# Two token norms: squares summed by one-column products on TensorE, root and reciprocal on 528 numbers, the result spread by the identity

## The chip, the cores and the metric

The kernel runs on all 8 cores of one Trainium2 chip, as eight copies of one program that do not talk to each other: every core receives the whole window of tokens that its own 64 tokens can look back on, and computes 64 rows of the output. The metric is the device time of the slowest core in microseconds. The time before is 719.78 us, the median of three runs (719.17 to 720.16).

A core has TensorE (PE, matrix products into the accumulator memory PSUM), VectorE (DVE), ScalarE (ACT), GpSimd (POOL) and SyncE (SP), which here only issues DMAs. Each engine runs its own list of instructions in order and waits on semaphores for the others.

## The reference

The block is one decoder layer: a feed-forward network with half weight, a mixing part of two branches (gated linear attention and top-k sparse attention), and a second feed-forward network. Every part begins with a norm of each token over its 1024 features:

```python
def rmsnorm(x, g):
    x32 = x.astype(jnp.float32)
    y = x32 * lax.rsqrt(jnp.mean(x32 * x32, axis=-1, keepdims=True) + EPS)
    return (y * g.astype(jnp.float32)).astype(x.dtype)

h = h + 0.5 * swiglu(rmsnorm(h, norm_ffn1[l]), ffn1_w_gate[l], ffn1_w_up[l], ffn1_w_down[l])
u = rmsnorm(h, norm_mix[l])
(gq, gk, gv, gr, glr, dq, dk_, dv_, iq, ik, iw, ga, gb) = split_in(u @ w_in[l])
y_a = gla_mixer(gq, gk, gv, gr, glr, gla_w_lr[l], gla_b_lr[l], gla_norm[l])
y_b = dsa_mixer(dq, dk_, dv_, iq, ik, iw, rel_bias)
merged = jax.nn.sigmoid(ga) * (y_a @ w_up_a[l]) + jax.nn.sigmoid(gb) * (y_b @ w_up_b[l])
h = h + merged @ w_out[l]
h = h + 0.5 * swiglu(rmsnorm(h, norm_ffn2[l]), ffn2_w_gate[l], ffn2_w_up[l], ffn2_w_down[l])
```

The change is about the first two norms, over all 528 tokens of the window (16 meta tokens and 512 others): the one ahead of the first feed-forward network and the one ahead of the mixing part.

## The kernel before

**Layout and stages.** The hidden state lies transposed, `hT`: 128 partitions of features, eight tiles `m` of 528 tokens (number 0 to 7). A norm is linear per token apart from its factor `rstd`, so the products run on x times the gain, and `rstd` is multiplied in when a result leaves PSUM. Precision is kept by splitting: every weight tile and x are written as a high part and a low remainder, and three products (high by high, low x, low weight) are added up (`chunk_mm`, L725 to L743). Each of them is two instructions of 264 tokens, so one feature step `k` is six instructions and a tile of eight steps 48, which the trace shows as 24 pairs.

Weight tiles come in one stream `g` = 0 to 96: pairs of gate and up tiles and down tiles of the first network, then `misc` (g = 92) and four `gk` tiles of the mixing part. For each, SyncE loads `raw` (three buffers), ScalarE rounds the high part (`hi`, L465 to L470), GpSimd subtracts for the low part (`lo`, L409 to L413), and TensorE multiplies. x is split by ScalarE (`gained`, L472, high part `xh`) and VectorE (`x_low`, L1187, low part `xl`). Everything behind the stream works with weights that are loaded into ring buffers as TensorE frees them.

**First norm, in the prelude.** After 14 warm-up products on a constant (L776), TensorE takes the first half of tile 0, of tile 1, then the second halves, step by step as the low parts of x come. The squares of x are made by GpSimd (tiles 0 to 3, L421) and ScalarE (4 to 7, L479), VectorE adds the eight into `ssum` (L1192 to L1201), and TensorE multiplies `ssum` by a matrix of 1/1024, which sums over the partitions and leaves the same row in all of them (`norm_sum`, L745 to L749). ScalarE takes the root of the 528-wide result (L501), VectorE the reciprocal, again 528 wide, into `rstd` (L1205). The first result that needs it is tile 0's, in `normed` (L1211). Tile 3 needs PSUM banks that this frees.

**Second norm.** The last eight down tiles (g = 84 to 91) finish one tile of `hT` each; ScalarE then makes its high part and its square, VectorE its low part and the addition (L1252 to L1256). TensorE runs the misc tile as the low parts come, then `norm_sum(1)` (L822), then two `gk` tiles. ScalarE issues four DMAs for the attention's bias strips (L533 to L535) ahead of the root. With `rstd` VectorE writes the normed x, `u` (L1264, L1268); TensorE needs it from `gate_z` and the `iq` product on (L848 to L852).

**Order.** Nothing is scheduled: each engine's list is written out by hand, and buffers, PSUM banks and semaphores set what waits. The program is one block per engine inside `build`.

## Time and profile before

| | |
|---|---|
| time, median of 3 runs | 719.78 us (719.17 to 720.16) |
| the profiled execution's own time | 718.96 us |
| its slowest core's span | 717.1 us (the eight cores: 707.6 to 717.1) |
| TensorE busy | 681.2 us, 95% of the span |
| VectorE, ScalarE, GpSimd busy | 281.4, 206.6, 201.1 us |
| granted TensorE clock, mean of the slowest core | 0.982 |
| DMA | 123.42 MB, mean 172 GB/s |

The span runs from the first to the last instruction of the slowest core (core 4); all rows are of that core. Times in the rows are microseconds from the start of the span. A row of the timeline gives the start, the time that the merged instructions cover, the engine (PEld is TensorE's weight load, which runs beside its products), the line of the kernel, what it writes and reads, and how many there are; the bracket gives the idle time before it and what ended that. PEclk is the granted share of TensorE's full clock of 2.4 GHz: 1.00 or 0.50 in a stretch that does not straddle a change.

### The profile page before, as it was taken

The page shows a single profiled execution, that of the slowest core. Times are in us where ns is not written, and L with a number is a line of the kernel's source. Part 1 is how long each engine was busy: PE and PEld are TensorE (multiplying, and loading weights), DVE is VectorE, ACT ScalarE, POOL GpSimd, SP SyncE. Part 2 cuts the span into 40 slices and gives each one's busy share as a digit, 9 for nine tenths or more (in the row PEclk, how much of TensorE's full clock was granted, in tenths as well). Part 3 has the DMA queues.
Part 4 walks back from the last instruction along what each step waited for, and adds up shares of the span by engine and source line. Part 5 has one row for each costly group of instructions (what it writes and reads, how often), then busy time and mean ns, then how long its engine had stood idle before and what let it go on. Part 6 is the DMA issues. An engine that isn't in the chain of part 4 may idle for free. (4 is left out here: it accounts for less than half of the span.)

```text
span 717.1 us, 11231 instructions; the slowest of 8 cores (707.6 to 717.1 us)
## 1 busy us (share of the span) xinstructions
PE 681.2 (95%) x4955; PEld 570.3 (80%) x4955; DVE 281.4 (39%) x345; ACT 206.6 (29%) x314; POOL 201.1 (28%) x140
## 2 busy tenths in 40 slices
PE   5699999999999999999999989989999999999875
PEld 4699999899999999999999988835666844753343
DVE  3863263265326423543354776294523000011101
ACT  4332322222222222222222634217635320111010
POOL 2532633543364245424542442010080000000000
PEclk8989999999999999999999999999999999999989
DMA  8233833842552233213421322456981798699992
GB/s 237 72 108 88 278 106 82 277 142 74 165 188 74 59 99 128 72 57 104 143 64 45 108 106 110 164 225 202 320 317 57 299 327 314 216 322 330 328 353 123
DMA packets 24503, 123.42 MB, mean 172 GB/s; under 512 B 2864, under 2 KB 5680, under 8 KB 19976
## 3 DMA queue, kind: packets, MB, share of 16 engines
q1 hardware_dynamic: 23344, 121.14, 51.4%
q10 hardware_dynamic: 1112, 1.57, 0.7%
q8 instruction: 39, 0.64, 0.4%
q14 instruction: 8, 0.07, 0.0%
HBM read 122.42 MB, written 0.28 MB: 171 GB/s over the span
## 5 line engine op out<-in xcount | busy, mean ns | idle before, releaser
L412 POOL TENSOR_TENSOR wl<-raw,wh 128x1024 fp32r<-128x1024 f32 (+2 forms) x96 | 175.3, 1829 | 263.5 <-ACT wh L470 263.5
L740 PE MATMUL pb<-xh,wh 128*128 128x264 f32 x784 | 163.3, 290 | 12.7 <-DVE xl L1189 10.9
L740 PE MATMUL pb<-xl,wh 128*128 128x264 f32 x784 | 161.6, 288 | 0.0
L740 PE MATMUL pb<-xh,wl 128*128 128x264 f32 x784 | 161.3, 287 | 0.0
L470 ACT ACTIVATE wh<-raw 128x1024 fp32r<-128x1024 f32 (+2 forms) x97 | 80.6, 831 | 263.5 <-PE pb L740 241.6
L740 PEld LDWEIGHTS pb<-xh,wh 128*128 128x128 f32 x784 | 124.0, 191 | 16.0 <-issue 7.9
L740 PEld LDWEIGHTS pb<-xl,wh 128*128 128x128 f32 x784 | 123.3, 191 | 0.0
L740 PEld LDWEIGHTS pb<-xh,wl 128*128 128x128 f32 x784 | 123.2, 191 | 0.0
L740 PE MATMUL pb<-ah,wh 128*128 128x264 f32 x352 | 71.8, 285 | 0.0
L740 PE MATMUL pb<-ah,wl 128*128 128x264 f32 x352 | 71.6, 285 | 0.0
L740 PE MATMUL pb<-al,wh 128*128 128x264 f32 x352 | 71.6, 285 | 0.0
L1250 DVE SCALAR_TENSOR_TENSOR hT<-pb,hT 128x528 f32<-128x528 f32 x48 | 33.6, 707 | 71.8 <-PE pb L740 71.8
L740 PEld LDWEIGHTS pb<-ah,wh 128*128 128x128 f32 x352 | 54.8, 188 | 0.2
L740 PEld LDWEIGHTS pb<-al,wh 128*128 128x128 f32 x352 | 54.6, 188 | 0.0
L740 PEld LDWEIGHTS pb<-ah,wl 128*128 128x128 f32 x352 | 54.5, 188 | 0.0
L1229 DVE TENSOR_TENSOR g<-zg,sg 128x528 f32<-128x528 f32 x22 | 42.9, 1951 | 18.9 <-ACT sg L520 18.9
L999 PE MATMUL pb<-pT,utok 128*128 128x256 f32 (+1 forms) x128 | 43.6, 485 | 0.0
L1238 DVE TENSOR_TENSOR al<-actf,ah 128x528 fp32r<-128x528 f32 x22 | 35.7, 1623 | 19.3 <-ACT ah L524 19.3
L1211 DVE TENSOR_TENSOR zg<-pb,rstd 128x528 f32<-128x528 f32 x22 | 15.6, 708 | 63.2 <-PE pb L740 63.1
L999 PEld LDWEIGHTS pb<-pT,utok 128*128 128x128 f32 x128 | 23.7, 190 | 14.5 <-issue 12.7
L762 PE MATMUL pb<-ring,u 128*64 128x512 f32 (+1 forms) x176 | 32.5, 519 | 1.9 <-DMA ring<-in_w_own 1.9
L979 PE MATMUL pb<-u,qkT 128*128 128x264 f32 x128 | 29.6, 388 | 0.0
(251 smaller groups left out, 613.1 us busy)
## 6 DMA issues: line engine op xcount, KB each, us to landing
ring<-in_w_own SPq DMA_DIRECT2D x20, 2048.0 KB, 12.5
raw<-in_w_up SPq DMA_DIRECT2D x44, 512.0 KB, 3.8
ring<-in_w_own SPq DMA_DIRECT2D x20, 512.0 KB, 5.4
raw<-in_w_down SPq DMA_DIRECT2D x32, 256.0 KB, 2.7
late_gla<-in_w_own SPq DMA_DIRECT2D x3, 2048.0 KB, 16.3
late_bias<-in_w_own SPq DMA_DIRECT2D x3, 2048.0 KB, 19.3
late_rows<-in_w_own SPq DMA_DIRECT2D x3, 2048.0 KB, 21.0
ring<-in_w_own SPq DMA_DIRECT2D x3, 1536.0 KB, 24.5
```

The source lines that it names most:

```text
L412: pool.tensor_tensor(wl[:, g % SPLIT, 0:cols], raw[:, g % RAW, 0:cols], f(wh[:, g % SPLIT, 0:cols]), ALU.subtract).then_inc(s["w_lo"], 1)
L470: act.activation(wh[:, g % SPLIT, 0:cols], raw[:, g % RAW, 0:cols], ACT.Copy).then_inc(s["w_hi"], 1)
L740: mm = pe.matmul(pb[:, b + i, 0:HALF], w, x[:, k, i * HALF:(i + 1) * HALF], start=k == 0 and n == 0, stop=k == kts - 1 and n == 2)
L762: mm = pe.matmul(pb[g * OWN:(g + 1) * OWN, bank, 0:n], x(k0 + k), ring_at(name)[:, c:c + n], start=k0 + k == 0, stop=k0 + k == KT - 1)
L979: mm = pe.matmul(pb[:, 2 * (t % 2) + i, 0:HALF], qkT[:, k, t * P:(t + 1) * P], u[:, k, i * HALF:(i + 1) * HALF], start=k == 0, stop=k == K ...
L999: mm = pe.matmul(pb[:, bank, 0:n_out], utok[0:n, c - 1, m * P:(m + 1) * P], pT[0:n, c - 1, cols], start=False, stop=c == len(CHUNKS) - 1)
L1211: dve.tensor_tensor(two(dst), wide(PAIR[g]), two(rstd[:, :]), ALU.mult).then_inc(s["evac"], 1)
L1229: dve.tensor_tensor(g2[:, :], zg[:, :], sg[:, :], ALU.mult).then_inc(s["gated"], 1)
L1238: dve.tensor_tensor(al[:, k, :], actf[:, :], f(ah[:, k, :]), ALU.subtract).then_inc(s["act_lo"], 1)
L1250: dve.scalar_tensor_tensor(out=two(hT[:, m, :]), in0=wide(PAIR[g]), scalar=0.5, in1=two(hT[:, m, :]), op0=ALU.mult, op1=ALU.add).then_inc( ...
```

## The change

Per token 1024 squares have to be added and the factor be known to all partitions. After the change:

- ScalarE makes all eight squares of each norm, into eight buffers (`sq` and five that are free then, `rstd` the last).
- TensorE adds them up: for each of the 8 feature tiles and each of 6 spans of 88 tokens, the squares are the weights (128 partitions, 88 columns) and one column of 1/1024 is streamed, into column i of an 88x6 block of PSUM. A first product with zeros opens the block. So token 88 i + p stands at partition p, column i.
- ScalarE takes the root, VectorE the reciprocal, of 88x6 numbers.
- TensorE spreads them: six products with a column of the reciprocals, broadcast to 128 weight columns, and the identity as what is streamed, into 528 columns of PSUM; ScalarE copies these to `rstd`. They stand after five feature steps of tile 2, and after three of the first `gk` tile.
- GpSimd has no work in the prelude: VectorE makes the low parts of weight tiles 0 to 2.
- Loads in another order: the second quarter of x ahead of raw tile 1; the identity on SyncE's queue behind raw tile 2. The bias strips are issued after the index scores. 22 warm-up products instead of 14; their matrix is half ones over 1024, half zeros.

```diff
-WARMUP = 14
-CONSTS = 4
+WARMUP = 22
+CONSTS = 5
+SPAN, SPANS, ZEROS = 88, NT // 88, 64
...
-        nmax = put("nmax", [P, TILES])
-        rowsum = put("rowsum", [P, TILES])
+        few = [put(f"few{i}", [P, 8]) for i in range(2)]
+        rms_few, rstd_few = (x[0:SPAN, 0:SPANS] for x in few)
+        nmax, rowsum = (x[:, 0:TILES] for x in few)
...
-        ssum = put("ssum", [P, NT])
-        sq = [put(f"sq{i}", [P, NT]) for i in range(2)]
+        sq = [put(f"sq{i}", [P, NT]) for i in range(3)] + [zg, sg, g2, actf, rstd]
...
-                if n == 0:
+                if n == 1:
                     stream(1)
             for g in range(2, RAW):
                 stream(g)
-            for t, name in ((admit, "admit"), (stack, "stack"), (masks, "lvlmask"), (wlr, "w_lr")):
+            for t, name in ((ident, "ident"), (admit, "admit"), (stack, "stack"), (masks, "lvlmask"), (wlr, "w_lr")):
...
-            pool.memset(mean[:, :], 1.0 / D).then_inc(s["ones_ok"], 1)
-            pool.wait_ge(s["w_lo"], 1)
-            lo(1)
-            for m in range(KT // 2):
-                if m % 2 == 0:
-                    pool.wait_ge(h_in[m // 2], 16)
-                pool.tensor_tensor(sq_of(0, m)[:, :], hT[:, m, :], hT[:, m, :], ALU.mult).then_inc(s["squared_p"], 1)
-            for g in range(2, G_END):
+            pool.memset(mean[:, 0:ZEROS], 1.0 / D).then_inc(s["ones_ok"], 1)
+            pool.memset(mean[:, ZEROS:P], 0.0).then_inc(s["ones_ok"], 1)
+            pool.wait_ge(s["w_lo"], SPLIT)
+            for g in range(SPLIT, G_END):
                 lo(g)
...
+            def mean_root(n):
+
+                act.activation(rms2[:, :], eps[:, :], ACT.Sqrt)
+                act.wait_ge(s["ss_sum"], n + 1)
+                act.activation(rms_few, pb[0:SPAN, 4, 0:SPANS], ACT.Sqrt, bias=eps[0:SPAN, :]).then_inc(s["rms_ok"], 1)
+
+            def spread_rstd(n):
+
+                act.wait_ge(s["spread"], n + 1)
+                act.activation(two(rstd[:, :]), wide(4), ACT.Copy).then_inc(s["rstd_ok"], 1)
...
-                if m == 1:
+                if m == 3:
                     hi(1)
-            for m in range(KT // 2, KT):
-                square(0, m)
-                if m == KT // 2:
-                    hi(2)
+                elif m in (5, 7):
+                    square(m // 2 - 2)
+            square(2)
+            hi(2)
+            for m in range(3, KT):
+                square(m)
             hi(SPLIT)
             act.wait_ge(s["eps_ok"], 1)
-            act.activation(rms2[:, :], eps[:, :], ACT.Sqrt)
-            act.wait_ge(s["ss_sum"], 1)
-            root(two(sq[0][:, :]), wide(4), s["rms_ok"])
+            mean_root(0)
+            act.activation(frms[:, :], eps[:, :], ACT.Sigmoid)
+            spread_rstd(0)
...
             act.wait_ge(s["act_lo"], FT)
-            act.wait_ge(s["line_st"], 16)
-            for t in range(TILES):
-                act.dma_start(strip[:, t, :], bass.AP(bias_line, t * (AH // TILES) * LINE + OWN - 1,
-                                                      [[LINE, AH // TILES], [-1, OWN], [1, NT]])).then_inc(s["strip_in"], 16)
-            act.activation(rms2[:, :], eps[:, :], ACT.Sqrt)
-            act.wait_ge(s["ss_sum"], 2)
-            root(two(sq[0][:, :]), wide(4), s["rms_ok"])
+            mean_root(1)
+            spread_rstd(1)
...
             def norm_sum(n):
-                pe.wait_ge(s["ss_acc"], KT * (n + 1))
-                for i in range(2):
-                    mm = pe.matmul(pb[:, 4 + i, 0:HALF], mean[:, :], ssum[:, i * HALF:(i + 1) * HALF], start=True, stop=True)
+
+                for m in range(KT):
+                    pe.wait_ge(s["squared"], KT * n + m + 1)
+                    if m == 0:
+                        pe.matmul(pb[0:SPAN, 4, 0:SPANS], mean[:, 0:SPAN], mean[:, ZEROS:ZEROS + SPANS], start=True, stop=False)
+                    for i in range(SPANS):
+                        mm = pe.matmul(pb[0:SPAN, 4, i:i + 1], sq[m][:, i * SPAN:(i + 1) * SPAN], mean[:, 0:1],
+                                       start=False, stop=(m, i) == (KT - 1, SPANS - 1))
                 mm.then_inc(s["ss_sum"], 1)
+
+            def spread(n):
+
+                if n == 0:
+                    pe.wait_ge(s["consts2"], 16 * CONSTS)
+                pe.wait_ge(s["few_ok"], n + 1)
+                for i in range(SPANS):
+                    o = i % 3 * SPAN
+                    mm = pe.matmul(pb[:, 4 + i // 3, o:o + SPAN], rstd_few[:, i:i + 1].to_broadcast([SPAN, P]),
+                                   ident[0:SPAN, 0:SPAN], start=True, stop=True)
+                mm.then_inc(s["spread"], 1)
...
+                elif g == 2:
+                    chunk_mm(2, KT, xh, xl, None, range(0, 5))
+                    spread(0)
+                    chunk_mm(2, KT, xh, xl, None, range(5, KT))
...
-            chunk_mm(G_MISC + 1, KT, xh, xl)
+            chunk_mm(G_MISC + 1, KT, xh, xl, None, range(0, 3))
+            spread(1)
+            chunk_mm(G_MISC + 1, KT, xh, xl, None, range(3, KT))
...
-                dve.reciprocal(rstd[:, :], sq[0][:, :]).then_inc(s["rstd_ok"], 1)
+                dve.reciprocal(rstd_few, rms_few).then_inc(s["few_ok"], 1)
                 dve.wait_ge(s["rstd_ok"], n + 1)
...
+            lo(0)
+            dve.wait_ge(s["vecs_in"], 16)
             for m in range(KT):
                 x_low(m, V_FFN1, 0)
-            for m in range(KT):
-                add_square(0, m)
+                if m == 3:
+                    lo(1)
+            lo(2)
             inv_rms(0)
```

How TensorE's list changes at the first norm. Before, between the last products of tile 1 and the first of tile 2 (`xh`, `xl` and `wh`, `wl` are the high and low parts of x and of the weights) stand two products of the summed squares:

```order
L740 MATMUL pb<-xh,wh 128x264 x2
L740 MATMUL pb<-xl,wh 128x264 x2
L740 MATMUL pb<-xh,wl 128x264 x2
L748 MATMUL pb<-ssum,mean 128x264 x2
L740 MATMUL pb<-xh,wh 128x264 x2
L740 MATMUL pb<-xl,wh 128x264 x2
L740 MATMUL pb<-xh,wl 128x264 x2
```

After, at the same place, 49 products of the squares themselves, one buffer after the other:

```order
L741 MATMUL pb<-xh,wl 128x264 x2
L751 MATMUL pb<-mean 88x6
L753 MATMUL pb<-mean,sq_87 88x1 x6
L753 MATMUL pb<-mean,sq_88 88x1 x6
L753 MATMUL pb<-mean,sq_89 88x1 x6
L753 MATMUL pb<-mean,zg 88x1 x6
L753 MATMUL pb<-mean,sg 88x1 x6
L753 MATMUL pb<-mean,g_85 88x1 x6
L753 MATMUL pb<-mean,actf 88x1 x6
L753 MATMUL pb<-mean,rstd 88x1 x6
L741 MATMUL pb<-xh,wh 128x264 x2
```

The same rows stand at the second norm, between the misc tile and the first `gk` tile; the spread (L764, `128x88 x6`) follows five feature steps later here and three there.

ScalarE's list in the prelude before: the high parts of x (`xh`), the rounding of weight tiles (`wh`), and four squares (into `g_85`, `actf` and two `sq` buffers):

```order
L470 ACTIVATE wh<-raw 128x1024
L473 ACTIVATE xh<-hT,vecs 128x528 x2
L470 ACTIVATE wh<-raw 128x1024
L473 ACTIVATE xh<-hT,vecs 128x528 x6
L479 ACTIVATE g_85<-hT 128x528
L470 ACTIVATE wh<-raw 128x1024
L479 ACTIVATE actf<-hT 128x528
L479 ACTIVATE sq_88<-hT 128x528
L479 ACTIVATE sq_89<-hT 128x528
L470 ACTIVATE wh<-raw 128x1024
```

After, up to the rounding of tile 2:

```order
L462 ACTIVATE wh<-raw 128x1024
L465 ACTIVATE xh<-hT,vecs 128x528 x4
L462 ACTIVATE wh<-raw 128x1024
L465 ACTIVATE xh<-hT,vecs 128x528 x2
L469 ACTIVATE sq_87<-hT 128x528
L465 ACTIVATE xh<-hT,vecs 128x528 x2
L469 ACTIVATE sq_88<-hT 128x528
L469 ACTIVATE sq_89<-hT 128x528
L462 ACTIVATE wh<-raw 128x1024
```

The rounding of tile 1 now comes after four parts of x instead of two, three squares stand ahead of tile 2's rounding, and five more follow it.

## Rows read from the trace of the kernel before

**Rows 1.** The page: TensorE's busy time, and the chain of waits by engine.
```profile
PE 681.2 (95%) x4955; PEld 570.3 (80%) x4955; DVE 281.4 (39%) x345; ACT 206.6 (29%) x314; POOL 201.1 (28%) x140
...
PE 29%; DMA 7%; ACT 1%; DVE 1%; issue 0%; DVEq 0%
```

**Rows 2.** Timeline of TensorE, first norm: start, us, what, [idle before <-releaser].
```profile
25.45 0.51 PE L740 MATMUL pb<-xh,wh 128*128 128x264 f32 x2 [1.13 <-DVE xl L1189]
25.80 0.40 PE L740 MATMUL pb<-xl,wh 128*128 128x264 f32 x2
...
28.97 0.40 PE L740 MATMUL pb<-xh,wl 128*128 128x264 f32 x2
33.69 2.13 PE L748 MATMUL pb<-ssum,mean 128*128 128x264 f32 x4 [4.32 <-DVE ssum L1201]
...
43.23 0.41 PE L740 MATMUL pb<-xh,wh 128*128 128x264 f32 x2
```

**Rows 3.** Timeline of VectorE and GpSimd in the prelude.
```profile
7.77 1.23 DVE L1215 TENSOR_TENSOR wl<-raw,wh 128x1024 fp32r<-128x1024 f32 x1 [6.91 <-ACT wh L470]
11.77 1.45 DVE L1189 SCALAR_TENSOR_TENSOR xl<-hT,vecs,xh 128x528 fp32r<-128x528 f32 x2 [2.77 <-ACT xh L473]
...
13.69 2.37 POOL L412 TENSOR_TENSOR wl<-raw,wh 128x1024 fp32r<-128x1024 f32 x1 [12.76 <-ACT wh L470]
...
14.53 10.86 DVE L1189 SCALAR_TENSOR_TENSOR xl<-hT,vecs,xh 128x528 fp32r<-128x528 f32 x6 [1.31 <-ACT xh L473]
```

**Rows 4.** Busy time by stretch: us, each engine's, PEclk, DMA share, GB/s.
```profile
29.40:32.70 3.30, 0.00 (x0) 0.00 (x0) 3.09 (x3) 0.29 (x2) 1.23 (x1) 1.00 0.00 0
32.80:39.50 6.70, 5.81 (x22) 5.40 (x23) 3.64 (x3) 1.98 (x2) 0.00 (x0) 0.50 0.00 0
...
425.30:428.60 3.30, 3.30 (x15) 3.10 (x14) 0.00 (x0) 0.00 (x0) 0.00 (x0) 0.50 0.13 47
...
497.20:501.90 4.70, 4.70 (x42) 4.15 (x40) 0.00 (x0) 4.54 (x10) 0.00 (x0) 1.00 1.02 321
645.50:646.50 1.00, 1.00 (x36) 0.97 (x34) 0.00 (x0) 0.00 (x0) 0.00 (x0) 1.00 1.08 393
```

**Rows 5.** Timeline of TensorE, second norm and the gates behind it.
```profile
424.00 0.52 PE L740 MATMUL pb<-xh,wh 128*128 128x264 f32 x2 [2.09 <-DVE xl L1189]
...
438.77 0.41 PE L740 MATMUL pb<-xh,wl 128*128 128x264 f32 x2
...
443.87 0.51 PE L817 MATMUL pb<-mz,wz 48*128 48x264 f32 x2 [0.28 <-ACT zb L542]
```

**Rows 6.** Timeline of VectorE, second norm.
```profile
421.09 2.86 DVE L1189 SCALAR_TENSOR_TENSOR xl<-hT,vecs,xh 128x528 fp32r<-128x528 f32 x1
...
432.46 3.45 DVE L1205 RECIPROCAL rstd<-sq 128x528 f32<-128x528 f32 x1 [7.30 <-ACT sq L483]
```

**Rows 7.** Timeline of ScalarE in the prelude.
```profile
12.49 1.06 ACT L470 ACTIVATE wh<-raw 128x1024 fp32r<-128x1024 f32 x1 [0.21 <-DMA raw<-in_w_up]
13.77 1.36 ACT L473 ACTIVATE xh<-hT,vecs 128x528 fp32r<-128x528 f32 x2 [0.22 <-DMA hT<-in_xT]
15.88 1.36 ACT L473 ACTIVATE xh<-hT,vecs 128x528 fp32r<-128x528 f32 x2 [0.75 <-DMA hT<-in_xT]
17.52 1.36 ACT L473 ACTIVATE xh<-hT,vecs 128x528 fp32r<-128x528 f32 x2 [0.28 <-DMA hT<-in_xT]
18.78 0.63 ACT L479 ACTIVATE g<-hT 128x528 f32<-128x528 f32 x1
```

**Rows 8.** One-column products, their weight loads: timeline, and min/median/max of one (ns).
```profile
645.53 0.96 PEld L1150 LDWEIGHTS pb<-mean,h2s 128*64 128x64 f32 x30 [0.29 <-issue]
...
L1150 PEld LDWEIGHTS pb<-mean,h2s x32: 137/138/138, 645.1 to 646.4; 128*64 128x64 f32 x32
...
712.12 0.30 PEld L1178 LDWEIGHTS pb<-fsq,stack 128*128 128x128 f32 x2 [0.66 <-ACT fa L717]
...
L1178 PEld LDWEIGHTS pb<-fsq,stack x4: 186/188/189, 712.1 to 713.1; 128*128 128x128 f32 x4
```

More of the change, by code:

```diff
@@ L316, in ring_at @@
             return late[s_][:, :] if s_ in late else ring[:, s_, :]
-        names = """consts consts2 biases w_hi w_lo w_used evac x_hi x_lo squared squared_p ss_acc ss_sum rms_ok
+        names = """vecs_in consts2 biases w_hi w_lo w_used evac x_hi x_lo squared ss_sum rms_ok few_ok spread
             rstd_ok eps_ok lvl_cast ones_ok anew zh_ok wz_ok mz_ok ukeep_ok um_ok prm_ok ul_ok prm_in pl_ok gnorm_in
@@ L461, in _ @@
         def _(act):
-            act.dma_start(vecs[:, :], io["vecs"]).then_inc(s["consts"], 16)
-            act.dma_start(ident[:, :], io["ident"]).then_inc(s["consts"], 16)
+            act.dma_start(vecs[:, :], io["vecs"]).then_inc(s["vecs_in"], 16)
             def hi(g):
@@ L474, in gained, with square @@
                    .then_inc(s["x_hi"], 1)
[L476 to L479 removed]
+            def square(m):
+                act.activation(sq[m][:, :], hT[:, m, :], ACT.Square).then_inc(s["squared"], 1)
             def root(out, mean_square, then):
                 act.activation(out, mean_square, ACT.Sqrt, bias=eps[:, :]).then_inc(then, 1)
+            def mean_root(n):
[5 more added lines that the diff above has]
+                act.activation(two(rstd[:, :]), wide(4), ACT.Copy).then_inc(s["rstd_ok"], 1)
             hi(0)
[L486 removed]
+            act.wait_ge(s["vecs_in"], 16)
             for m in range(KT):
@@ L566, in _ @@
                 act.activation(two(t1[n % 2][:, :]), wide(4 + 2 * (n % 2)), ACT.Relu).then_inc(s["s_relu"], 1)
+            for t in range(TILES):
+                act.dma_start(strip[:, t, :], bass.AP(bias_line, t * (AH // TILES) * LINE + OWN - 1,
+                                                      [[LINE, AH // TILES], [-1, OWN], [1, NT]])).then_inc(s["strip_in"], 16)
             act.wait_ge(s["gqt_mm"], 1)
@@ L1190, in x_low @@
                                          op0=ALU.mult, op1=ALU.subtract).then_inc(s["x_lo"], 1)
-            def add_square(n, m):
-                if n == 0 and m < KT // 2:
-                    dve.wait_ge(s["squared_p"], m + 1)
-                else:
-                    dve.wait_ge(s["squared"], KT // 2 * n + m + 1 if n else m - KT // 2 + 1)
-                if m == 0:
-                    dve.tensor_copy(ssum[:, :], sq_of(n, 0)[:, :]).then_inc(s["ss_acc"], 1)
-                else:
-                    dve.wait_ge(s["ss_acc"], KT * n + m)
-                    dve.tensor_tensor(ssum[:, :], ssum[:, :], sq_of(n, m)[:, :], ALU.add).then_inc(s["ss_acc"], 1)
             def inv_rms(n):
                 dve.wait_ge(s["rms_ok"], n + 1)
-                dve.reciprocal(rstd[:, :], sq[0][:, :]).then_inc(s["rstd_ok"], 1)
+                dve.reciprocal(rstd_few, rms_few).then_inc(s["few_ok"], 1)
                 dve.wait_ge(s["rstd_ok"], n + 1)
@@ L1213, in _, with lo @@
             dve.memset(eps[:, :], EPS).then_inc(s["eps_ok"], 1)
-            dve.wait_ge(s["w_hi"], 1)
-            dve.tensor_tensor(wl[:, 0, :], raw[:, 0, :], f(wh[:, 0, :]), ALU.subtract).then_inc(s["w_lo"], 1)
-            dve.wait_ge(s["consts"], 32)
+            def lo(g):
+                dve.wait_ge(s["w_hi"], g + 1)
+                dve.tensor_tensor(wl[:, g, :], raw[:, g, :], f(wh[:, g, :]), ALU.subtract).then_inc(s["w_lo"], 1)
+            lo(0)
+            dve.wait_ge(s["vecs_in"], 16)
             for m in range(KT):
                 x_low(m, V_FFN1, 0)
-            for m in range(KT):
-                add_square(0, m)
+                if m == 3:
+                    lo(1)
+            lo(2)
             inv_rms(0)
```

13 lines of the change are left out of this document (2 added, 11 removed).

## The prediction

> **What bounds the kernel now.** I read the list of cores, the page's slices and chain of waits, then the timeline where the norms stand. TensorE is busy for 95% of the span, and the named pieces of the chain are mostly its own products, with loads that its products start by freeing a buffer [rows 1]. From 40 to 430 us it has no idle slice. So what it loses before 43 us or around 425 us is lost at the end, and later loads move with it.
>
> *Prelude.* A pair of products takes (28.97 - 25.80) / 13 = 0.244 us, a weight tile (24 pairs) 5.9 us; tiles 0 to 2 have run when tile 3 starts at 43.23 [rows 2]. What is late is VectorE: two low halves of x alone take 1.45 us, the next six 10.86, beside GpSimd's splits and squares [rows 3]. TensorE gets the last of them at 25.45. Then VectorE adds up eight squares, TensorE idles 4.32 us before the sum at 33.69 [rows 2], and its granted clock is 0.50 (1.2 of 2.4 GHz) from 32.8 to 39.5 [rows 4].
>
> *Second norm.* The last low half takes 2.86 us, behind an addition of squares and beside a split [rows 6]; TensorE waits 2.09 us for it, and the clock is 0.50 from 425.3 to 428.6 [rows 4, 5]. The two tiles behind the sum end at 438.77 + 0.24 = 439.0. ScalarE's root stands behind four DMA issues, and VectorE waits 7.30 us for it [rows 6]; but TensorE has tiles to do meanwhile and loses 0.28 afterwards [rows 5].
>
> **Prelude, part by part.** The squares leave GpSimd and the additions leave VectorE, which takes splits 0 to 2 at 1.23 us each where GpSimd needs 2.37 [rows 3]. Two loads change places: raw tile 1 was there at 12.49, the next three pieces of x (two tiles each) at 13.77, 15.88 and 17.52 [rows 7]. Now x 2 and 3 come near 12.5 and raw tile 1 near 13.8; ScalarE rounds it until 14.9, VectorE splits it until 16.2. x 4 and 5 are rounded from 15.88 to 17.2, one square (0.63) goes between, x 6 and 7 end at 19.2, and their low halves (0.73 each) at 20.0. TensorE does tile 0's first half before 16.8 (partly at half clock, as now), tile 1's first half by 19.5, the two second halves by 25.4, and waits for none: the low half that it got at 25.45 is over five early. The last square ends at 24.4 (a rounding of 1.06 and six squares behind 19.8). So the sum starts at 25.4 instead of 33.69. The eight more warm-up products end before tile 0 can start: nothing. GpSimd's next split, tile 3's, is ready by 28 (a rounding of 1.06 and 2.37 behind the last square) and wanted at 35 at the earliest: nothing. The constant ident, moved from ScalarE's queue to SyncE's behind the first loads, is needed only by the spread.
>
> **The sum on TensorE.** Per norm there are 1 + 48 products, and an fp32 product is two passes (two products gave the x4 at 33.69): 98 passes, each with its own load of 88 weight columns and one streamed column. The trace has this form in two sizes [rows 8]. With 64 columns, both halves of the array side by side, 30 loads took 0.96 us; less 0.14 for one, 14 steps of 58.7 ns. With 128 columns two loads took 0.30; less 0.19, 109 ns. On the line between, 88 columns make 58.7 + 24/64 x 50 = 78 ns, and 98 passes 7.6 us. Bounds: 30 ns a pass if loads overlap as those of the two halves do (2.9 us), and 109 ns, the 128-column form (10.7 us). I take 78, both rows being the same operation. The spread adds 12 passes with 128 weight columns: 12 x 109 ns = 1.3 us. Neither can cost less than nothing, since both stand in TensorE's own order.
>
> The new waits: ScalarE waits for the sum and for the spread, with the rounding of tile 4 queued behind; that is wanted 5.9 us after tile 3 starts, and rounding and split need 1.06 + 2.37 = 3.4. Root, reciprocal and the way between the engines hide under five and three k-steps (3.7 and 2.2 us). The copy to rstd (a 528-wide one, 0.63 like a square) and the first normed tile fit into the 2.2 us that tile 2 still has; without that cover some 0.5 us would show before tile 3.
>
> **The clock in the sum decides.** The level halved 3.4 us after an idle stretch began (idle from 29.4, 0.50 at 32.8; idle from 421.9, 0.50 at 425.3). It was whole 5.9 us after work resumed the first time and 3.4 us after the fall the second [rows 4, 5]. In 4.7 us of 128-column transposes, and around the 64-column form, it stays at 1.00 [rows 4]. No row has seven microseconds of one-column products. Between two loads such a product streams one column where a tile product streams 264, so I count the stretch as nearer to idle than to work.
>
> The Trainium skill (TensorE: Matmul & The Clock Gate, Part 4: PE-mode transpose) says that transposes do not count as busy like other products and do not bring on the full clock; the transposes here ran at 1.00 to the end, so the trace does not bear it out. By the page one-column products would be no better and the result were the forecast; by the row, taken for all short products, it were rival 1.
>
> If the level falls 3.4 us into the sum, 44 passes are done; 54 at twice 78 ns add 4.2 us, and 4.6 us of tile work at half level (3.4 to 5.9 in the rows) lose 2.3. Sum and tail then cost 14.1 us instead of 7.6.
>
> **Second norm.** Without the addition ahead of it, the last low half (0.73) can be done before TensorE wants it at 421.9; the 2.09 idle goes, and the fall of the clock behind it. If GpSimd's split still catches it, up to 2.1 comes back. The sum starts at 421.9 + 3 x 0.244 = 422.6. The strip issues move behind the index scores; there they could hold up one of the loads that TensorE waits for; I take nothing, and keep 1 us of it in the range. rstd comes some 6 us earlier against the tiles, which is worth the 0.28.
>
> **The total, against the profiled execution (718.96 us; the median, 719.78, lies 0.8 above).** Prelude: 25.4 + 14.1 + 5.9 + 1.3 = 46.7 against 43.23, +3.5. Second norm: 422.6 + 14.1 + 1.3 + 11.8 = 449.8 against 439.0, less 0.3, +10.5. Together +14.0: 733.0, on the median's scale 733.8. I say 733.
>
> **Rivals.**
> 1. The clock stays whole. For it: weight loads keep the engine occupied, and the 64-column form kept 1.00; but that was 1 us between full products. Prelude 25.4 + 7.6 + 5.9 + 1.3 = 40.2, -3.0; second norm 443.3, +4.3 - 0.3. Total +1.0: 720.8. What the prelude wins is spent at the second norm, where there was little idle time to win.
> 2. The passes are cheap: 30 ns, a sum 2.9 us, and the clock holds. Prelude 35.5, -7.7; second norm 438.6, -0.4 - 0.3. Total -8.4: 711; with a late fall of the clock 714. From about 60 ns a pass and a whole clock on it is faster. For it: the time per record of the 64-column form. Against it: that form uses the two halves of the array in turn, these 88 columns one place. The Trainium skill (same page, Back-to-back issue gap) gives a floor of about 25 ns between products of up to 64 streamed columns, by which a sum were 98 x 25 = 2.5 us; the 128-column rows show 109, so here the load, not the floor, would set the pace.
> 3. A pass takes 109 ns and the clock falls: 31 passes in 3.4 us, 67 at 218 = 14.6, 2.3 of tail: 20.3 a norm, 6.2 more than forecast at each, 746.
>
> **Chances.** Forecast 0.68, its own range 727 to 740 (73 to 90 ns a pass, a tail of 3.4 to 5.9 us); rival 1 0.14; rival 2 0.10; rival 3 0.08. About 0.2% (1.4 us: 718.3 to 721.2) is what a measurement of this kernel can tell from no change, and rival 1 lies at that bound: 0.10 of it same, 0.04 slower. So faster 0.10, same 0.10, slower 0.80. The range goes from the lower edge of rival 1, 718, to 742, between the forecast's own range and rival 3.
>
> **What would show it.** After: 96 records of L753 a norm and their loads 78 ns apart; granted clock 0.50 inside and behind both sums; the first one-column product near 25.4 and 422.6, with no wait for a low half just before; tile 3 starting near 46.7; GpSimd without a split until 25. The prediction is wrong if the clock stands at 1.00 through a sum, if loads are 40 ns apart or less, or if the sum starts well after 25.4 because squares or landings came late.

## The result

The changed kernel takes 741.34 us (median of 4 runs, 740.65 to 744.88) where the kernel before takes 719.47, so the medians differ by 21.9 us; the ratio to the time before is 1.0328, 95% interval 1.0291 to 1.0364. Some executions of a kernel fall into a slower state, in which the cores of one die show a lower granted clock, and the times given here are medians of the other runs. The forecast was 733, a loss of 14, and 741 lies above the 727 to 740 that it gave its own account. Its direction and most of its terms hold; some 8 us are missing, and they are not in the sums.

In the profiled execution core 6 is the slowest (738.9 us). Its page, against [rows 1]:

```profile
PE 708.2 (96%) x5183; PEld 598.5 (81%) x5183; DVE 255.7 (35%) x331; ACT 208.9 (28%) x321; POOL 189.4 (26%) x135
...
PE   7999999999999999999999999958999999999966
...
PEclk9789999999999999999999959988999999999998
...
DMA  8123834733631243115212402462992889699993
```

VectorE and GpSimd have 26 and 12 us less to do, TensorE is busy 27 us longer, with one-column products and at a lower clock. In its busy line there is a hole, the 5 in the slice from 480 to 499 us, and the clock has dents in the second and third slice, where the first sum is, in the slice from 425, where the second is, and at the hole.

Cores differ by some us in when their first loads land, and this profile is of another core than the one before. So this table gives, for each landmark on TensorE, the median over the eight cores of its start, read from every core's timeline (us):

| landmark | before | after | difference |
|---|---|---|---|
| first weight tile | 12.0 | 10.7 | -1.3 |
| first product of the first norm's sum | 32.8 | 23.4 | -9.4 |
| bias line's products, behind tile 5 | 59.2 | 61.3 | +2.1 |
| first product of the second norm's sum | 421.3 | 421.5 | +0.2 |
| index weights, behind the two `gk` tiles | 434.2 | 448.5 | +14.3 |
| transposes of `gq` | 471.6 | 483.6 | +12.0 |
| first product of the keys | 480.7 | 505.1 | +24.4 |
| first product of the last weights | 678.8 | 701.5 | +22.7 |
| end of the span | 714.6 | 735.3 | +20.7 |

Down to the index weights the loss is the forecast's 14. Then 12.4 us come between the transposes of `gq` and the keys, in a stretch of which the prediction had said that it costs nothing, and behind the keys 3.6 come back (1.8 by means over the cores in place of medians).

**The first sum**, TensorE on core 6 (answers [rows 2]; columns: start, us, what):

```profile
23.71 0.25 PE L751 MATMUL pb<-mean 128*88 128x6 f32 x2
23.82 2.96 PE L753 MATMUL pb<-mean,sq 128*88 128x1 f32 x36
26.64 1.30 PE L753 MATMUL pb<-mean,zg 128*88 128x1 f32 x12
27.80 1.90 PE L753 MATMUL pb<-mean,sg 128*88 128x1 f32 x12
...
33.08 1.90 PE L753 MATMUL pb<-mean,rstd 128*88 128x1 f32 x12
34.84 0.79 PE L741 MATMUL pb<-xh,wh 128*128 128x264 f32 x2
...
40.70 0.54 PE L741 MATMUL pb<-xl,wh 128*128 128x264 f32 x2
...
41.32 1.47 PE L764 MATMUL pb<-ident,few 88*128 88x88 f32 x12
```

No row has a bracket: TensorE does not wait here. 36 passes lie 26.64 - 23.82 = 2.82 us apart from start to start, 78 ns each; from 27.4 on twelve take 1.76 us (from the row at 27.80 to the next, left out, at 29.56), 147 ns each. The busy time by stretch shows why (columns: us, busy us and instructions of TensorE, its weight loads, VectorE, ScalarE and GpSimd, granted clock, DMA share, GB/s; answers [rows 4]):

```profile
23.70:27.20 3.50, 3.50 (x48) 3.50 (x46) 0.00 (x0) 1.80 (x3) 2.34 (x1) 1.00 0.00 0
27.40:40.90 13.50, 13.50 (x80) 13.50 (x80) 0.19 (x1) 1.75 (x3) 0.00 (x0) 0.50 0.00 1
...
422.00:426.60 4.60, 4.60 (x57) 4.60 (x55) 0.91 (x2) 0.00 (x0) 0.00 (x0) 1.00 0.00 0
426.80:443.70 16.90, 16.90 (x96) 16.90 (x96) 1.97 (x4) 2.26 (x4) 0.79 (x1) 0.50 0.00 1
```

Engine and weight loads are busy without a gap, and yet the clock goes to 0.50 on this core some 3.5 us after the first one-column product, in both sums. On the eight cores it is 2.9 to 5.3 us, and the level stays at 0.50 for 10 to 17 us.

VectorE and GpSimd in this prelude (answers [rows 3]): four low halves in 2.81 us, 0.70 each, where two took 1.45 and the next six 10.86, and no split on GpSimd until 24.16:

```profile
10.48 2.81 DVE L1212 SCALAR_TENSOR_TENSOR xl<-hT,vecs,xh 128x528 fp32r<-128x528 f32 x4 [2.00 <-ACT xh L465]
...
24.16 2.34 POOL L409 TENSOR_TENSOR wl<-raw,wh 128x1024 fp32r<-128x1024 f32 x1 [23.18 <-ACT wh L462]
```

**The hole**, TensorE and ScalarE on core 6 (ACTq is ScalarE's queue, here the time that a transfer's issue holds it):

```profile
500.71 1.11 PE L771 MATMUL pb<-ident,dqtok 128*128 128x128 f32 x4 [9.68 <-ACT dqtok L574]
```

```profile
473.16 10.64 ACTq L566 DMA_DIRECT2D strip<-bias_line  x4
487.48 0.38 ACT L569 ACTIVATE qo<-pb 128x256 f32<-128x256 f32 x1 [13.72 <-PE pb L771]
487.55 12.46 ACTq L573 DMA_DIRECT2D gnorm<-in_gnorm  x1
500.06 0.60 ACT L574 ACTIVATE dqtok<-pb 128x512 f32<-128x512 f32 x1 [12.19 <-issue]
```

TensorE needs transposes of dqtok, ScalarE's copy to it takes 0.60 us, and in front of the copy stands the issue of a load that nobody needs yet, gnorm, for 12.46 us. The change had put the issues of the four strips just ahead of it. On all eight cores that issue stands 12.5 to 14.7 us, where before the change it takes 0.36 to 0.37 (the kernel before, core 4):

```profile
475.10 0.36 ACTq L572 DMA_DIRECT2D gnorm<-in_gnorm  x1
475.51 0.60 ACT L573 ACTIVATE dqtok<-pb 128x512 f32<-128x512 f32 x1
```

The wait on TensorE is 9.7 to 11.9 us after the change, and around its end the clock is 0.50 for 10 us or more (core 6 again):

```profile
491.00:494.90 3.90, 0.03 (x2) 0.00 (x0) 3.73 (x9) 0.00 (x0) 0.00 (x0) 1.00 0.96 350
495.00:505.10 10.10, 4.39 (x12) 1.72 (x14) 8.85 (x18) 1.77 (x6) 0.00 (x0) 0.50 0.35 138
```

The first of these rows shows something more: while ScalarE waits, the transfers run at 350 GB/s. The next loads of `w_own` are on the way too, and may be late themselves. Whether the stuck issue or those loads cost the 12 us is what the first experiments ask.

### The profile page after: what moved, and what is told of

Its sections match the earlier page's. It is cut to its first block, busy times and chain, and to the rows that moved or that the text cites. A ratio compares the mean times of both kernels' runs of the same rounds, so it can differ in the third digit from the quotient of the medians.

```text
span 738.9 us, 11661 instructions; the slowest of 8 cores (730.2 to 738.9 us)
## 1 busy us (share of the span) xinstructions
PE 708.2 (96%) x5183; PEld 598.5 (81%) x5183; DVE 255.7 (35%) x331; ACT 208.9 (28%) x321; POOL 189.4 (26%) x135
## 4 chain that ended last, share of the span: by engine, by line
PE 90%; DMA 6%; ACT 2%; ACTq 1%; DVE 1%; issue 0%; SPq 0%; DVEq 0%
PE pb L741 57%; PE pb L779 8%; PE pb L1022 5%; DMA late_rows<-in_w_own 5%; PE pb L1002 4%; PE pb L753 3%; PE pb L1107 2%; PE pb L1192 1%; DMA raw<-in_w_up 1%; ACTq L573 1%; PE pb L923 1%; PE pb L1042 1%; PE pb L1084 1%; PE pb L1149 1%; PE pb L771 1%; PE pb L950 1%
## 5 line engine op out<-in xcount | busy, mean ns | idle before, releaser
L409 POOL TENSOR_TENSOR wl<-raw,wh 128x1024 fp32r<-128x1024 f32 (+2 forms) x94 | 169.5, 1806 | 289.4 <-ACT wh L462 289.3
L1223 DVE TENSOR_TENSOR zg<-pb,rstd 128x528 f32<-128x528 f32 x22 | 15.6, 707 | 67.3 <-PE pb L741 59.3
L1022 PEld LDWEIGHTS pb<-pT,utok 128*128 128x128 f32 x128 | 23.7, 190 | 14.5 <-issue 12.7
L779 PE MATMUL pb<-ring,u 128*64 128x512 f32 (+1 forms) x176 | 34.2, 539 | 0.0
```

Source lines behind the costliest of these rows:

```text
L409: pool.tensor_tensor(wl[:, g % SPLIT, 0:cols], raw[:, g % RAW, 0:cols], f(wh[:, g % SPLIT, 0:cols]), ALU.subtract).then_inc(s["w_lo"], 1)
L779: mm = pe.matmul(pb[g * OWN:(g + 1) * OWN, bank, 0:n], x(k0 + k), ring_at(name)[:, c:c + n], start=k0 + k == 0, stop=k0 + k == KT - 1)
L1022: mm = pe.matmul(pb[:, bank, 0:n_out], utok[0:n, c - 1, m * P:(m + 1) * P], pT[0:n, c - 1, cols], start=False, stop=c == len(CHUNKS) - 1)
L1223: dve.tensor_tensor(two(dst), wide(PAIR[g]), two(rstd[:, :]), ALU.mult).then_inc(s["evac"], 1)
```

## Experiments

The theory after the result, called theory 1 in the expectations below: the one-column sums cost what the prediction said, and the missing 8 us are the strips, which fill ScalarE's queue and delay gnorm's issue and with it dqtok. The rival to its second half: the strips' traffic holds up the loads of `w_own`, whoever waits for what.

**gnorm on another queue** (run gnorm_pool).

```diff
@@ GpSimd
             pool.wait_ge(s["w_used"], G_END)
+            pool.dma_start(gnorm[:, :], io["gnorm"]).then_inc(s["gnorm_in"], 16)
@@ ScalarE
             act.wait_ge(*ring_free("dq1"))
-            act.wait_ge(s["w_used"], G_END)
-            act.dma_start(gnorm[:, :], io["gnorm"]).then_inc(s["gnorm_in"], 16)
             act.activation(dqtok[:, :], pb[:, 6, :], ACT.Copy, scale=DH ** -0.5).then_inc(s["dq_ev"], 1)
```

> The changed kernel, with one load moved: that of gnorm is issued from GpSimd's queue instead of ScalarE's. In the trace of the changed kernel the issue of gnorm stands 12.46 us on ScalarE's queue (487.55 to 500.01), behind four strip issues that take 10.64 us, and the copy to dqtok, for which TensorE then waits 9.68 us on that core, stands behind it. Theory 1 (the issue blocks ScalarE): the wait shrinks to about 1 us, the clock does not fall behind it, and the stretch from the transposes of gq to the keys' products goes from 21.5 back to about 9 us, as before the change; of the 12.4 us the last loads take back 1 to 2, so 730 to 732. Rival (the strips' transfers hold up the loads of w_own, whoever issues gnorm): the wait stays near 10 us and the time at 741.

Measured: 736.89 us, ratio 1.0255 (1.0202 to 1.0309), 4.5 us less than the changed kernel, between what the two sides had said; the intervals of the two kernels overlap, so the traces have to decide. Both sides are partly right. The copy to dqtok comes close behind qo, and the wait for it is gone; TensorE now waits one step later, for a load (core 4), and against theory 1 the clock still falls there, for 3.4 to 6.8 us:

```profile
488.89 0.66 PE L770 MATMUL pb<-ident,dqtok 128*128 128x128 f32 x4
493.45 5.18 PE L778 MATMUL pb<-ring,u 128*64 128x512 f32 x16 [3.90 <-DMA ring<-in_w_own]
```

Waits from the transposes of gq to the keys go from 10.7 (median of the cores) to 3.9, before the change 1.1. The stretch itself goes from 21.5 to 13.5 us, before 9.1. So of 12.4 us the stuck issue has 8.0, and 4.4 are left (by means over the cores 6.6 and 5.1). What is left is a late load: the 2 MB of `w_own` issued 3.3 us ahead of the transposes of `gq` take 9.0 us from issue to landing before the change and 11.8 here (medians). In the run strips_spread below, with the strips issued elsewhere, they take 8.9.

**The strips alone** (run strips_only): the kernel before, with its four strip issues moved behind the index scores as the change has them.

```diff
@@ ScalarE, ahead of the second norm's root
-            act.wait_ge(s["line_st"], 16)
-            for t in range(TILES):
-                act.dma_start(strip[:, t, :], ...).then_inc(s["strip_in"], 16)
@@ ScalarE, behind the index scores
+            act.wait_ge(s["line_st"], 16)
+            for t in range(TILES):
+                act.dma_start(strip[:, t, :], ...).then_inc(s["strip_in"], 16)
             act.wait_ge(s["gqt_mm"], 1)
```

> The kernel before, with one part of the change: the four strip loads are issued behind the index scores. Theory 1: the issue of gnorm then finds the queue full here too, TensorE waits some 10 us for the copy to dqtok, and the time is 729 to 732; the root of the second norm, freed of the issues ahead of it, comes earlier, which is worth 0.3 us at most. Rival (the wait needs what else is late in the changed kernel): within 2 us of before, 718 to 722.

Measured: 728.78 us, 9 more than the kernel before (719.77) and just under theory 1's range. The three runs lie far apart (721.92, 728.78, 730.66), and the traced one is the first of them, at the top of the rival's range, so here too the trace has to tell. It is not what theory 1 says: gnorm's issue is stuck on three cores only, for 6.4 to 7.7 us, and takes 0.36 us on five; TensorE waits 3.2 to 5.6 us on every core, on those three for dqtok and on the other five for the load. The order strips, then gnorm, is that of the changed kernel, and so is the time between them: 14.4 us from the first strip's issue to gnorm's, on every core of both. What else differs on this queue? One thing only: the change had moved the load of ident from ScalarE to SyncE.

**ident back, and ident moved alone** (runs ident_back and strips_and_ident).

```diff
@@ ident_back: the changed kernel
             act.dma_start(vecs[:, :], io["vecs"]).then_inc(s["vecs_in"], 16)
+            act.dma_start(ident[:, :], io["ident"]).then_inc(s["vecs_in"], 16)
...
-            for t, name in ((ident, "ident"), (admit, "admit"), (stack, "stack"), (masks, "lvlmask"), (wlr, "w_lr")):
+            for t, name in ((admit, "admit"), (stack, "stack"), (masks, "lvlmask"), (wlr, "w_lr")):
@@ strips_and_ident: the run strips_only
-            act.dma_start(ident[:, :], io["ident"]).then_inc(s["consts"], 16)
...
-            for t, name in ((admit, "admit"), (stack, "stack"), (masks, "lvlmask"), (wlr, "w_lr")):
+            for t, name in ((ident, "ident"), (admit, "admit"), (stack, "stack"), (masks, "lvlmask"), (wlr, "w_lr")):
```

> The changed kernel with one edit: the load of ident is issued from ScalarE's queue again, as before the change, ahead of everything else. In the changed kernel gnorm's issue stands 12.5 to 14.7 us on all eight cores; in the run strips_only, with the same order of strips and gnorm, 6.4 to 7.7 us on three cores and 0.36 us on five. The one other difference on that queue is the load of ident. Theory 1 (where in the queue's store of transfers the strips fall decides whether gnorm finds room): with ident back the issue stands 6 to 8 us on some cores and 0.36 on the others, and the time falls to 734 to 738. Rival (ident has nothing to do with it, the load of the transfers at that time has): 12 to 15 us on all cores and about 741, as in the changed kernel.

> The run strips_only (the kernel before with the strips behind the index scores) with one edit more: ident is loaded from SyncE's queue, as the change does. Theory 1 (the place in the queue's store): gnorm's issue stands 12 to 15 us on all cores, as in the changed kernel, and the time is 731 to 735. Rival: as strips_only, three cores with 6 to 8 us, 722 to 731.

Measured: ident_back 738.36 us (1.0238, 1.0161 to 1.0315), gnorm's issue 5.6 to 6.6 us on three cores and 0.36 on five. strips_and_ident 729.93 us (1.0121, 1.0045 to 1.0197), the issue 8.5 to 15.6 us on all eight. By these times, two runs each, the first is 0.4 us above its theory's range and the second 1 us below it, in its rival's range and hardly above strips_only. The median of the eight cores' spans is steadier than the slowest core: 731.2 in both runs of ident_back against 735.0 to 736.5 in the changed kernel, 725.0 in both runs of strips_and_ident against 718.1 to 719.9 in strips_only. In the traces both show what theory 1 says, long issues on three cores or on all. Core 4 of the two:

```profile
472.37 10.26 ACTq L567 DMA_DIRECT2D strip<-bias_line  x4
486.75 0.36 ACTq L574 DMA_DIRECT2D gnorm<-in_gnorm  x1
```

```profile
458.01 10.62 ACTq L564 DMA_DIRECT2D strip<-bias_line  x4
472.38 14.08 ACTq L571 DMA_DIRECT2D gnorm<-in_gnorm  x1
...
487.16 1.12 PE L753 MATMUL pb<-ident,dqtok 128*128 128x128 f32 x4 [11.29 <-ACT dqtok L572]
```

On which queue a load of 64 KB is issued at the start of the program decides how long an issue some 470 us later stands, where four strips go just ahead of it. That is shown in four kernels, by one trace of each and by the spans. That it is the place of the strips in the queue's store which the load shifts is an inference, and why three cores differ from five no run shows.

**The strips one at a time** (run strips_spread).

```diff
             hi(G_MISC + 3)
+            strip_load(0)
...
             gate_logits(0)
+            strip_load(1)
...
             gate_logits(1)
+            strip_load(2)
...
             gate_logits(3)
+            strip_load(3)
...
-            for t in range(TILES):
-                act.dma_start(strip[:, t, :], ...).then_inc(s["strip_in"], 16)
```

> The changed kernel with one edit: the four strip loads are issued one at a time, each behind one of ScalarE's instructions between the second norm and the index scores (behind the rounding of tile 100, and behind the gates' logits 0, 1 and 3), 4 to 11 us apart; gnorm stays on ScalarE's queue. Theory 1 (four strips in one go fill the queue and their traffic stands in the way of the loads of w_own; both end with the place, and what is then left of the loss is the one-column sums): each issue takes about 0.6 us, the wait for dqtok is gone, TensorE waits 1 to 3 us in the stretch from the transposes of gq to the keys' products, as before the change; 10 to 12 us less there than in the changed kernel, of which the loads at the end take back 1 to 3: 730 to 734, the sum that the prediction came to without a price for the strips. Rival (the strips' bytes hold up the loads wherever they are issued in this stage): a wait of 4 us or more stays, and 735 to 738, as with gnorm on GpSimd's queue.

Measured: 730.2 us, ratio 1.0143 (1.0118 to 1.0168). Waits in the stretch are 1.0 us, as before the change, the stretch takes 9.4 us, and no issue on ScalarE's queue is held on core 4:

```profile
439.56 0.61 ACTq L539 DMA_DIRECT2D strip<-bias_line  x1
...
459.83 0.49 ACTq L539 DMA_DIRECT2D strip<-bias_line  x1
...
484.55 0.36 ACTq L578 DMA_DIRECT2D gnorm<-in_gnorm  x1
```

With the strips out of the way, what is left is near what the prediction had summed up: 730.2 measured and 733 forecast, a loss of 10.8 us where 14 were said. The place of the strips is worth 11 us, somewhat more than was missing.

**One-column products among tiles** (run one_col_among_tiles, built on gnorm_pool).

```diff
                     elif m > 1:
                         chunk_mm(g, n, ah, al)
+                        if first + n == FT:
+                            norm_sum(1, [m - 2])
...
-            norm_sum(1)
+            norm_sum(1, range(KT - 2, KT))
```

> The changed kernel with gnorm on GpSimd's queue as in the run gnorm_pool, and the one-column products of the second norm put one feature tile at a time between the last weight tiles of the first network: six groups of twelve passes there, the last two where all eight were. Theory 1 (a pass costs 78 ns at the full clock, and the rest of the 14 us at the second norm is the clock that falls in a stretch of nothing else): the clock stays at 1.00, each group takes 0.94 us, the second norm costs 7.6 + 1.3 us instead of 14 to 15, so 5 to 7 us less than gnorm_pool: 724 to 726. Rival (one-column products bring the clock down wherever they stand, or the price of a pass is 147 ns by itself): no gain or a loss against gnorm_pool, 730 or more.

Measured: 733.31 us, ratio 1.0191 (1.0153 to 1.0229). By the time the rival's range (730 or more) is met and theory 1's (724 to 726) is missed, and the interval overlaps that of gnorm_pool. In the trace the mechanism of theory 1 holds all the same: the clock is whole on every core from 400 us to the wait for a load, and a group of twelve takes 0.89 us from start to start, 74 ns a pass (core 4):

```profile
417.65 1.03 PE L752 MATMUL pb<-mean,sg 128*88 128x1 f32 x12
418.54 0.49 PE L740 MATMUL pb<-ah,wh 128*128 128x264 f32 x2
```

```profile
400.00:430.00 30.00, 30.00 (x281) 30.00 (x280) 12.93 (x15) 16.00 (x24) 15.43 (x9) 1.00 0.38 106
```

The index weights come 5.3 us earlier than in gnorm_pool (443.5 against 448.9, medians), inside the 5 to 7; at the end of the spans only 2.3 are left: the waits for loads behind it grow (from 3.9 to 5.4 us in the stretch of the keys, 1.7 to 2.7 from there to the last weights, 10.1 to 10.7 at these). A late stage that waits for loads takes back a part of what is won before it.

**One pass instead of two** (run one_pass_columns, built on gnorm_pool): squares and mean column in the type of the split operands, two equal columns streamed.

```diff
-        sq = [put(f"sq{i}", [P, NT]) for i in range(3)] + [zg, sg, g2, actf, rstd]
+        sq = [put(f"sq{i}", [P, NT], F32R) for i in range(3)]
+        put = region(Z0, S0)
+        sq += [put(f"sq{i}", [P, NT], F32R) for i in range(3, 7)] + [region(N0)("sq7", [P, NT], F32R)]
...
-                        mm = pe.matmul(pb[0:SPAN, 4, i:i + 1], sq[m][:, i * SPAN:(i + 1) * SPAN], mean[:, 0:1],
+                        mm = pe.matmul(pb[0:SPAN, 4, 2 * i:2 * i + 2], sq[m][:, i * SPAN:(i + 1) * SPAN], mean_r[:, 0:2],
```

> [...] 49 passes a norm instead of 98, each with 88 weight columns. Theory 1 (the load of 88 columns sets the pace at 78 ns, and the clock falls some 3.5 us into the sum): 3.8 us instead of 11.6 a norm, the fall of the clock hits the tile behind the sum instead of the sum; 6 to 9 us less at each norm, of which the loads at the end take back a part: 720 to 726. Rival 1 (the pace is set by the number of records or another type's load, 150 ns each): no gain, 735 to 738. Rival 2 (the clock does not fall any more): 716 to 719.

Measured: 723.01 us, ratio 1.0045 (1.0014 to 1.0076), as theory 1 has it. 48 products start 29.53 - 25.77 = 3.76 us before the tile behind them, again 78 ns each: a pass with 88 weight columns costs the same in both types. The clock still falls, 2.6 to 5.2 us after the first of these products, that is towards the end of the sum or behind it; it does so at the second norm on all cores and at the first on seven, while core 3 keeps 1.00 there. On core 5 it falls behind the sum:

```profile
25.77 3.90 PE L757 MATMUL pb<-mean_r,sq 128*88 128x2 f32 x48
29.53 0.49 PE L744 MATMUL pb<-xh,wh 128*128 128x264 f32 x2
...
30.82 0.57 PE L744 MATMUL pb<-xh,wl 128*128 128x264 f32 x2
31.18 0.65 PE L744 MATMUL pb<-xh,wh 128*128 128x264 f32 x2
```

**Wide sums** (run wide_sum): the prelude of the change, but the mean matrix stationary and the squares streamed, one pass of 264 columns each, the second norm's two products behind each of the last weight tiles, root and reciprocal on 528 columns as before, strips behind every second of those tiles, ident on ScalarE's queue as before. A first form of it (run wide_sums), with the mean matrix itself written in the type of the split operands, gave no time.

```diff
+                    for i in range(2):
+                        mm = pe.matmul(pb[:, 4 + i, 0:HALF], mean_r[:, :], sq[m % 3 if n else m][:, i * HALF:(i + 1) * HALF],
+                                       start=m == 0, stop=m == KT - 1)
...
+                dve.reciprocal(rstd[:, :], work[:, :]).then_inc(s["rstd_ok"], 1)
...
                     gained(m, V_MIX)
-                    square(m)
+                    square(1, m)
+                    if m % 2:
+                        strip_load(m // 2)
```

> The changed kernel's prelude (GpSimd idle, VectorE's splits, order of loads), but the squares are rounded to the type of the split operands and summed by wide products in one pass: the mean matrix stationary, 264 columns of squares streamed, 16 products a norm, in the second norm two behind each of the last weight tiles; root and reciprocal on 528 columns as before the change; the strips are issued one behind every second of the last weight tiles, gnorm on ScalarE. Theory 1 (the one-column passes and the clock they lose are the price, the earlier start in the prelude is the gain): 16 x 0.122 = 2.0 us a sum, clock at 1.00, the part of the first network behind tile 2 starts 10 to 12 us earlier than before, the idle 2.09 us at the second norm and its fall of the clock are gone, no wait of 10 us for dqtok: 10 to 15 us less than before, 705 to 710, as the loads at the end take back 1 to 3. Rival (root and a reciprocal of 3.45 us then end last ahead of tile 3, and the loads at the end take back the rest): 711 to 717.

Measured: 707.11 us, ratio 0.9811 (0.9779 to 0.9843): 13 us less than before, as theory 1 has it, and faster than the kernel before and the changed one. The sum takes 1.94 us, the tile behind it starts at the full clock (core 3):

```profile
26.50 2.10 PE L753 MATMUL pb<-sq,mean_r 128*128 128x264 f32 x16
28.44 0.41 PE L742 MATMUL pb<-xh,wh 128*128 128x264 f32 x2
```

```profile
24.00:30.00 6.00, 6.00 (x51) 6.00 (x51) 0.62 (x1) 4.04 (x6) 2.39 (x1) 1.00 0.01 3
```

By medians the bias line comes at 49.8 (before 59.2), the index weights at 423.7 (434.2), the end at 700.5 (714.6). Several things differ from the changed kernel at once; against strips_spread, whose strips are out of the way too, the index weights come 24.9 us earlier (448.6) and the time is 23 us less, so most of the gain is the form and the place of the sums. The reciprocal of 3.45 us, which the change cuts to 0.19, is there again, from 29.38 to 32.83 on that core, and hides under tile 2: with 0.71 us for the first normed tile it ends at 33.6, and tile 3 is due at 28.44 + 5.9 = 34.3.

**GpSimd back in the prelude** (run wide_gpsimd, built on wide_sum).

```diff
@@ GpSimd
-            pool.wait_ge(s["w_lo"], SPLIT)
+            pool.wait_ge(s["w_lo"], 1)
...
-            for g in range(SPLIT, G_END):
+            for g in range(1, G_END):
@@ VectorE
-                if m == 3:
-                    lo(1)
-            lo(2)
```

> The run wide_sum with one edit: GpSimd splits weight tiles 1 and 2 in the prelude, where VectorE did. Theory 1 (GpSimd's splits take 2.4 us each and slow VectorE's low halves beside them from 0.75 to 1.4 us and more): TensorE waits for low halves or for tile 1, its first tiles end 2 to 5 us later, and the time is 2 to 5 us above wide_sum. Rival (there is cover enough in tiles 0 and 1): within 1 us of wide_sum.

Measured: 709.48 us, ratio 0.9834 (0.9798 to 0.9870); the interval overlaps that of wide_sum, so the time does not decide. On four cores TensorE waits for tile 1's split, on core 3 for 2.25 us; the split takes GpSimd 2.34 us:

```profile
13.34 2.34 POOL L409 TENSOR_TENSOR wl<-raw,wh 128x1024 fp32r<-128x1024 f32 x1 [12.05 <-ACT wh L464]
...
15.73 0.51 PE L742 MATMUL pb<-xh,wh 128*128 128x264 f32 x2 [2.25 <-POOL wl L409]
```

So it is the slower split itself; VectorE's low halves, which the expectation saw slowed, hardly stand beside GpSimd's splits there and keep 0.73 us each. The sum starts 1.3 us later by medians (25.6 against 24.3), and the spans end 0.5 us later (701.0 against 700.5). What an idle GpSimd in the prelude is worth in the end, this measurement can't tell from nothing.

## Why the prediction was right or wrong

**Prelude: right.** The sum was to start at 25.4 where it stood at 33.69, 12.7 us behind the first tile; on the same core it starts 12.3 behind it, and behind the first tile's start no product waits for a low half of x; on four cores one waits up to 0.43 us for the split of tile 1. Tiles up to 5 end 2.1 us later by medians, 3.5 was forecast. The working had the first tile start when it did before; it started 1.3 us earlier, and most of the difference is that. Root (0.26 us), reciprocal (0.19, against 3.45 in [rows 6]) and copy hide under tile 2 as said, and the spread takes TensorE 1.26 us for the 1.3.

**The price of a pass: right.** It was 78 ns, from a line between two forms of [rows 8], and 78 were measured; at half level 147 instead of 156. The Trainium skill (TensorE: Matmul & The Clock Gate, LDWEIGHTS) states a load time that goes by columns alone, by which 88 columns take an estimated 73 ns; the rows at the full level have 74 to 78, at half level twice that.

**The clock: right.** It was to fall 3.4 us into the sum and did so after 2.9 to 5.3 on the eight cores. Sum and tail were to cost 14.1 us. On core 6 the first sum takes 34.84 - 23.71 = 11.1, and 6.1 us of tile work at half level lose 3.1: 14.2. Rivals 1 to 3 all needed another clock or another pass.

**Second norm: right, with one term too small.** The 2.09 us of waiting are gone. From the sum's first product to the index weights 27.2 us were forecast; they are 25.5 to 28.7 on the eight cores, as the half level lasts longer on some. The freed root was to be worth 0.3 us, read from one wait for zb in [rows 5]; the stretch from the index weights to the sum of the index scores is 2.3 us shorter by medians (23.4 against 25.7), since other cores had waited longer there, three of them with a fall of the clock. A wait read on one core stood for eight.

**The strips: wrong.** This is the step that failed: "The strip issues move behind the index scores; there they could hold up one of the loads that TensorE waits for; I take nothing, and keep 1 us of it in the range." They cost 12.4 us where they stand: 4.4 by holding up such a load, which the sentence named and priced at nothing, and 8.0 by something it did not name, the instructions queued behind them on their own engine. The prediction had a sign of the second: in [rows 6] VectorE waits 7.30 us for a root that stands behind the same four issues, and the list of what would be behind them in the new place (qo, the issue of gnorm, dqtok) was to be read in the code. It went through those lists for the waits that it added, and not for the transfers that it moved. That ident leaves ScalarE's queue was booked as needed only by the spread; what it does to the queue's room was not asked.

**The end: a step that was not there.** "What it loses [...] is lost at the end" holds only in part. Of 24.4 us at the keys 20.7 arrive at the end; in the last stages TensorE waits for loads, and in the changed kernel it waits less.

By its own terms the sum without the strips, 733, is near the 730.2 of strips_spread; the 741.3 are these and the strips' 12.4, less what the end gives back. That the terms add up so well is in part luck. The loss at the index weights is 14.3, as forecast, but up to the second sum it is some 1 us less than was said, and behind that some 1 us more: the forecast compared with core 4, one of three cores where the clock had fallen behind the second sum before the change, and where that stretch took 14.3 us against a median of 12.9. Behind the index weights the freed root and the last loads give back some 4 us in strips_spread, where 0.3 were said.

## What to carry to other kernels

When a transfer moves in a program's order, price three things: the time that its issue holds the engine, every instruction behind it on that engine and who waits for those, and the loads that run at the same time. A sum over partitions on TensorE is cheap with the matrix of ones stationary and the data streamed wide, and dear with the data as weights and one column streamed, since each pass then pays a full load and the stretch loses the clock. A saved 3.45 us of reciprocal is worth nothing where a tile's products cover it anyway.

## What the runs showed of the hardware

- **A busy TensorE can lose its clock.** For 13.5 us products and weight loads were both busy without a gap, and the granted clock was 0.50. Before it fell, TensorE had done 2.9 to 5.3 us of one-column products. Single groups of twelve such passes between tiles (0.89 us each) leave it at 1.00, and so do 16 products of 264 columns. In or just behind a sum of the one-pass form, 3.9 us long at the full clock, it fell in 15 of 16 cases.
- **An issue's time depends on what its queue was given long before.** With four strips just ahead of it, gnorm's issue took 0.36 us on five cores and 5.6 to 7.7 on three with ident's 64 KB at the head of the queue, and 8.5 to 15.6 on all eight without it, in two kernels each. With the strips spread it took 0.36 without ident too.
- **Strips move on few engines.** While only they run, the DMA share is 0.13 and they move 45 GB/s:

```profile
474.00:485.00 11.00, 11.00 (x71) 7.49 (x71) 8.85 (x17) 0.00 (x0) 2.25 (x5) 1.00 0.13 45
489.00:497.00 8.00, 2.03 (x10) 0.43 (x6) 7.62 (x17) 0.00 (x0) 0.00 (x0) 0.87 1.00 370
```

  0.13 is two of 16. The Trainium skill (DMA: Bandwidth & Descriptors, Why a DMA increments its semaphore by 16 and not by 1) says that a transfer is shared among the largest number of engines, up to 16, that divides its slowest dimension on both sides; a strip's source has two heads there, so the row agrees. In the second row the loads of `w_own` take all engines, and ScalarE's queue moves 0.05 MB in 8 us where it had moved 0.48 MB in the 11 us of the first: the strips hardly advance while gnorm's issue stands. No run here tried strips on more engines.
